# Macaron encoder step on eight cores: another order of work in the first three chunks of the first feed-forward

### Which function is being tuned?

```python
def rms_norm(x, g):
    y = xf * lax.rsqrt(jnp.mean(xf * xf, axis=-1, keepdims=True) + RMS_EPS)
    return y * g
def swiglu(x, w_gate, w_up, w_down):
    return (jax.nn.silu(x @ w_gate) * (x @ w_up)) @ w_down
# D_MODEL 1024, D_FF 2816, SEQ 1024, all in float32
h = x + 0.5 * rms_norm(swiglu(rms_norm(x, ff1_pre_g), ff1_w_gate, ff1_w_up, ff1_w_down), ff1_post_g)
...                       # token mixer
h = h + 0.5 * rms_norm(swiglu(rms_norm(h, ff2_pre_g), ff2_w_gate, ff2_w_up, ff2_w_down), ff2_post_g)
return rms_norm(h, final_g), rows
```

### What does the change do?

The input's first block is loaded as two halves on two semaphores, behind the gains; the splits of chunk 0's A21 weights go behind those of the first block; `input_sums` moves from behind the gate products of chunk 1 to behind its A21 product; chunk 2 runs its seven products in another order and its four down slices after all of them; and the order of copies, splits, gates and hidden tiles on ScalarE, VectorE and GpSimd in chunks 1 and 2 is written anew.

```diff
--- before.py
+++ after.py
@@ -178,7 +178,9 @@
 OPS = list(PRODUCT)
 
 PROGRAM = ["A12", "A11", "A22", 0, "S1", "S2", 1, "S4", "S3", 2, 3]
-SECOND_ORDER = ["A11", "S1", "A12", "S2", "S4", "S3", "A22"]
+
+FIRST_PROGRAM = ["A11", "A12", "S1", "S2", "S4", "S3", "A22", 0, 1, 2, 3]
+SECOND_ORDER = ["A11", "S1", "S2", "S4", "A12", "S3", "A22"]
 HIGH_ORDER = ["A11", "A12", "A22", "S1", "S2", "S4", "S3"]
 LOW_ORDER = ["A11", "A22", "S1", "A12", "S2", "S4", "S3"]
 FIRST_COPIES = ["g0", "g1", "u0", "u1"]
@@ -199,9 +201,14 @@
     return FIRST_SPLITS.index((c, op)) + 1
 
 
+def program(c):
+
+    return PROGRAM if c > FIRST else FIRST_PROGRAM
+
+
 def product_n(c, op):
 
-    return FIRST_PRODUCTS + len(OPS) * (c - FIRST) + [o for o in PROGRAM if o in OPS].index(op) + 1
+    return FIRST_PRODUCTS + len(OPS) * (c - FIRST) + [o for o in program(c) if o in OPS].index(op) + 1
 
 
 def high_n(c, op):
@@ -472,8 +479,8 @@
         setup_v, lam_prod, in_sums, lam_exp, zeroed = (
             sem(n) for n in ("setup_v", "lam_prod", "in_sums", "lam_exp", "zeroed"))
 
-        ones_ready, diag_ready, x_scaled, t_added, op_hi_x, op_lo_x = (
-            sem(n) for n in ("ones_ready", "diag_ready", "x_scaled", "t_added", "op_hi_x", "op_lo_x"))
+        ones_ready, diag_ready, x_scaled, t_added, op_hi_x, op_lo_x, x0_second = (
+            sem(n) for n in ("ones_ready", "diag_ready", "x_scaled", "t_added", "op_hi_x", "op_lo_x", "x0_second"))
         a11_in, a21_in, a12_in, a22_in = (sem(n) for n in ("a11_in", "a21_in", "a12_in", "a22_in"))
         wd_in = [sem("wd_in0"), sem("wd_in1")]
         op_added, op_hi_ready, op_ready, wd_hi, wd_ready, product_done, copied, combined = (
@@ -773,8 +780,9 @@
                     sp.dma_start(flat(vadd), past_v[pair + 1, :, :]).then_inc(vadd_in, 16)
 
             load_a11(0)
-            load_x(0)
             sp.dma_start(gains[:], gains_d).then_inc(gains_in, 16)
+            sp.dma_start(x_raw[:, 0, tile(0)], xT[0, :, tile(0)]).then_inc(x_in[0], 16)
+            sp.dma_start(x_raw[:, 0, tile(1)], xT[0, :, tile(1)]).then_inc(x0_second, 16)
             load_a21(0)
             sp.wait_ge(a11_in, 16)
             load_x(1)
@@ -917,6 +925,8 @@
                 for t in range(NT):
                     if c and (row, k) == (0, 0):
                         pe.wait_ge(copied, copy_n(c - 1, f"{part}{t}"))
+                    if c == 0 and part == "g" and row == 0:
+                        pe.wait_ge(op_lo_x, X_SPLIT_N[f"B1{t + 1}", k])
                     hi, lo = x_operand(f"B{row + 1}{t + 1}", k)
                     last = split3(pe, ps[:, FIRST_BANK[f"{part}{t}"], :], hi_w[:, k, :], lo_w[:, k, :], hi, lo,
                                   start=(row, k) == (0, 0), stop=(row, k) == (1, KH - 1))
@@ -924,7 +934,6 @@
 
             def chunk_0():
                 for k in range(KH):
-                    pe.wait_ge(op_lo_x, X_SPLIT_N["B12", k])
                     for part, op in (("g", "A11"), ("u", "A21")):
                         if k == 0:
                             pe.wait_ge(op_ready, first_n(0, op))
@@ -945,8 +954,8 @@
                         for k in range(KH):
                             last = first_slice(1, part, op, row, k)
                         last.then_inc(product_done, 1)
-                    if part == "g":
-                        input_sums()
+                        if op == "A21":
+                            input_sums()
 
             def down_slice(c, i):
 
@@ -1251,7 +1260,7 @@
             chunk_0()
             chunk_1()
             for c in range(FIRST, HIDDEN):
-                for item in PROGRAM:
+                for item in program(c):
                     if item in OPS:
                         product(c, item)
                     else:
@@ -1384,7 +1393,10 @@
                     act.activation(hi, x_fp32(block, j), ACT.Copy).then_inc(op_hi_x, 1)
                 else:
                     k = x_slice(block, j)
-                    act.wait_ge(x_in[k], 16)
+                    if (block, j) == ("B12", 0):
+                        act.wait_ge(x0_second, 16)
+                    else:
+                        act.wait_ge(x_in[k], 16)
                     act.activation(hi, x_fp32(block, j), ACT.Copy, scale=pre_gain(k)).then_inc(op_hi_x, 1)
 
             def first_high(c, op):
@@ -1420,6 +1432,8 @@
             def copy_out(c, part):
 
                 op = {"g0": "A11", "u1": "S1", "g1": "S2", "u0": "S3"}[part]
+                if c == FIRST and part == "u1":
+                    act.wait_ge(op_ready, low_n(c, "A22"))
                 act.wait_ge(product_done, product_n(c, op))
                 act.activation(h_part(c, part), ps[:, PRODUCT[op][0], :], ACT.Copy).then_inc(copied, 1)
 
@@ -1487,8 +1501,6 @@
             def chunk(c):
                 n = c + 1
                 more = n < HIDDEN
-                if c == 2:
-                    down_high(2, 0)
                 down_high(c, 1)
                 copy_out(c, "g0")
                 if more:
@@ -1517,13 +1529,14 @@
 
             def first_chunks():
                 first_high(0, "A11")
-                first_high(0, "A21")
                 act.wait_ge(gains_in, 16)
                 for j in range(KH):
                     input_hi("B11", j)
                     input_hi("B12", j)
                     if j:
                         input_scale(j - 1)
+                    else:
+                        first_high(0, "A21")
                 first_high(0, "A12")
                 first_high(0, "A22")
                 input_scale(KH - 1)
@@ -1542,37 +1555,59 @@
                     if n == 1:
                         for part in FIRST_COPIES[2:]:
                             first_copy(0, part)
-                    if n == 2:
-                        row_square(6)
-                        row_square(7)
-                    for j in range(KH):
-                        input_hi(block, j)
+                    if n < 2:
+                        for j in range(KH):
+                            input_hi(block, j)
+                row_square(6)
+                row_square(7)
+                op_high(2, "A11")
+                act.wait_ge(sq_ready, NB)
+                for part in FIRST_COPIES[:2]:
+                    first_copy(1, part)
+                for op in SECOND_ORDER[1:5]:
+                    op_high(2, op)
                 act.wait_ge(in_sums, 1)
                 act.activation(lame[:], bank_pairs[1][:, 0, 0:2], ACT.Exp).then_inc(lam_exp, 1)
                 input_root()
                 act.preload_act_table_set(SILU)
-                act.wait_ge(sq_ready, NB)
-                for part in FIRST_COPIES[:2]:
-                    first_copy(1, part)
-                gate_silu(0, 0)
-                gate_silu(0, 1)
-                for op in SECOND_ORDER[:4]:
-                    op_high(2, op)
-                gate_silu(1, 0)
-                hidden_hi(0, 0)
-                gate_silu(1, 1)
-                hidden_hi(0, 1)
-                op_high(2, "S4")
-                op_high(2, "S3")
+                for t in range(NT):
+                    gate_silu(0, t)
                 for part in FIRST_COPIES[2:]:
                     first_copy(1, part)
+                op_high(2, "S3")
                 op_high(2, "A22")
                 for t in range(NT):
+                    gate_silu(1, t)
+                copy_out(2, "g0")
+                for j in range(KH):
+                    input_hi("T4", j)
+                for t in range(NT):
+                    hidden_hi(0, t)
+                copy_out(2, "u1")
+                for q in range(2):
+                    down_high(2, q)
+                copy_out(2, "g1")
+                for t in range(NT):
                     hidden_hi(1, t)
+
+            def chunk_first():
+                c, n = FIRST, FIRST + 1
+                op_high(n, "A11")
+                op_high(n, "A12")
+                gate_silu(c, 0)
+                gate_silu(c, 1)
+                copy_out(c, "u0")
+                for op in ("A22", "S1", "S2", "S4"):
+                    op_high(n, op)
+                for t in range(NT):
+                    hidden_hi(c, t)
+                down_high(n, 0)
+                op_high(n, "S3")
 
             act.preload_act_table_set(LN_EXP)
             first_chunks()
-            for c in range(FIRST, HIDDEN):
+            chunk_first()
+            for c in range(FIRST + 1, HIDDEN):
                 chunk(c)
             act.preload_act_table_set(LN_EXP)
             for step in ACT_BRIDGE:
@@ -1983,13 +2018,10 @@
             def chunk(c):
                 n = c + 1
                 more = n < HIDDEN
-                if c > 2:
-                    add_down(c - 1, 3)
+                add_down(c - 1, 3)
                 gate_sum(c, 0)
                 if more:
                     op_low(n, "A11")
-                if c == FIRST:
-                    down_low(c, 0)
                 down_low(c, 1)
                 add_down(c, 0)
                 if more:
```

(56 more changed lines are left out.)

### What does the profiler show before the change?

How to read it: one execution, slowest core, us unless ns; L and a number is a source line. 1 busy time by engine, 2 the same in 40 slices (tenths; PEclk the granted TensorE clock), 3 DMA queues, 4 the chain that set the end, 5 groups by cost and what they waited for, 6 DMA issues and landing times. The chain is left out here.

```text
span 1166.3 us, 15593 instructions; the slowest of 8 cores (1157.1 to 1166.3 us)
## 1 busy us (share of the span) xinstructions
PE 1119.0 (96%) x6130; PEld 965.4 (83%) x6130; DVE 660.6 (57%) x970; ACT 423.3 (36%) x752; POOL 261.8 (22%) x182
## 2 busy tenths in 40 slices
PE   6889999999999999999999999989999999989996
PEld 5668888888888888888888876778999889889996
DVE  6766666666666666666666489666646444232202
ACT  7843333333333333333333255544545323220001
POOL 0132233332223333333333000222242322000001
PEclk9989999999999999999999999989999999999998
DMA  9411111111111111111111241311211310999940
GB/s 271 129 55 55 55 55 55 55 55 47 53 55 55 55 55 52 47 47 52 48 48 53 85 151 68 115 53 44 89 55 26 106 44 15 307 302 310 289 127 19
DMA packets 48392, 106.53 MB, mean 91 GB/s; under 512 B 5696, under 2 KB 18496, under 8 KB 48192
## 3 DMA queue, kind: packets, MB, share of 16 engines
q1 hardware_dynamic: 48320, 105.54, 29.2%
HBM read 103.39 MB, written 2.13 MB: 90 GB/s over the span
## 5 line engine op out<-in xcount | busy, mean ns | idle before, releaser
L875 PE MATMUL ps<-operands_a,op_hi 128*128 128x512 f32 x352 | 138.2, 392 | 10.5 <-DVE b L1861 10.5
L1832 DVE TENSOR_TENSOR op_lo<-op_sum,op_hi 128x512 fp32r<-128x512 f32 x118 | 90.8, 782 | 97.5 <-POOL op_sum L2435 96.3
L876 PE MATMUL ps<-operands_a,op_hi 128*128 128x512 f32 x352 | 137.6, 391 | 0.0
L877 PE MATMUL ps<-operands_a,op_lo 128*128 128x512 f32 x352 | 137.4, 390 | 0.0
L875 PE MATMUL ps<-hidden_r,wdh 128*128 128x512 f32 x320 | 125.6, 392 | 3.2 <-DVE wdl L1867 3.2
L2441 POOL TENSOR_TENSOR hidden<-hidden,rstd 128x512 f32<-128x512 f32 x44 | 70.2, 1596 | 258.8 <-ACT hidden L1469 258.8
L876 PE MATMUL ps<-hidden_r,wdh 128*128 128x512 f32 x320 | 125.5, 392 | 0.0
L877 PE MATMUL ps<-hidden_r,wdl 128*128 128x512 f32 x320 | 125.5, 392 | 0.0
L1979 DVE TENSOR_TENSOR y<-ps,y 128x1024 f32<-128x1024 f32 x72 | 87.8, 1219 | 53.9 <-PE ps L877 53.9
L1424 ACT ACTIVATE hidden<-ps 128x512 f32<-128x512 f32 x80 | 47.9, 599 | 183.0 <-PE ps L877 181.5
L1069 PE MATMUL ps<-x,wh 128*128 128x512 f32 (+1 forms) x320 | 97.8, 379 | 0.2 <-POOL wl L2465 0.2
(11 more groups left out here) (278 smaller groups left out, 2254.5 us busy)
## 6 DMA issues: line engine op xcount, KB each, us to landing
w<-wg SPq DMA_DIRECT2D x22, 512.0 KB, 8.1
w<-wu SPq DMA_DIRECT2D x22, 512.0 KB, 8.2
w<-wd SPq DMA_DIRECT2D x22, 512.0 KB, 6.1
wd_raw<-wd SPq DMA_DIRECT2D x80, 128.0 KB, 2.3
a_raw<-wg SPq DMA_DIRECT2D x22, 256.0 KB, 3.2
a_raw<-wu SPq DMA_DIRECT2D x22, 256.0 KB, 3.8
op_sum<-wg SPq DMA_DIRECT2D x20, 256.0 KB, 3.3
op_sum<-wu SPq DMA_DIRECT2D x20, 256.0 KB, 2.5
```

The lines of the kernel that those rows point to most:

```text
L875: pe.matmul(out, wa, xa, start=start, stop=False, skip_group_check=True)
L876: pe.matmul(out, wa, xb, start=False, stop=False, skip_group_check=True)
L877: return pe.matmul(out, wb, xa, start=False, stop=stop, skip_group_check=True)
L1832: dve.tensor_tensor(op_lo[:, op_slot(op), :, :], op_fp32(c, op), op_hi[:, op_slot(op), :, :].bitcast(F32), ALU.subtract).then_inc(op_ready, 1)
```

### What were the times without the change?

| what | value |
|---|---|
| time, median of 3 | 1167.68 us (1167.43 to 1319.33) |
| profiled execution, its own time | 1168.45 us |
| its span, slowest core | 1166.3 us |
| spans of the eight cores | 1157.1 to 1166.3 us |
| granted clock, mean, die 0 and die 1 | 0.989 and 0.990 |
| TensorE busy | 1119.0 us, 96% |
| VectorE, ScalarE, GpSimd busy | 57%, 36%, 22% |

### What did the forecast say?

TensorE was taken as the bound, busy 1119 of 1166 us. Savings of 2.0 + 3.2 + 1.4 + 5.4 + 2.6 = 14.6 us, with 1.6 us left for a new wait, took 13 us off 1167.7: 1154.7 us, range 1150.5 to 1160.5.

### Faster or slower?

Change in run time: -1.1%.

The changed kernel took 1154.34 us, median of six executions (1153.06 to 1181.78); the kernel before, beside it, ran between 1166.68 and 1319.33 us. Executions in which a die had a lower clock and took longer are left out of every ratio here, which leaves 1153.06 to 1154.74 us against 1166.68 to 1167.68 us. The ratio is 0.9887, 95% interval 0.9869 to 0.9905: about 13.2 us less. In a second comparison the same kernel gave 0.9888 (0.9866 to 0.9910).

A forecast was written before the change was run, and what follows sets the result against it.

The forecast's parts named there:

- TensorE bounds the later stages and carries the gain through: Stages after the changed part: TensorE bounds them, so the early gain reaches the end, 13 us off 1167.7.
- sums, 3.2 + 1.4 us: Norm's sums after A21's product: 3.2 us of idling for the diagonals saved, about 1.4 us from sums at higher clock.
- a wait behind a root 4 us later: Strongest way to slower: the later root delays the third chunk's hidden tiles, waits drop the clock, ending at 1172 us.
- Start, 2.0 us: First matmul needs only the left half's low part: 2.0 us off, as the second block's load then becomes the limit.
- Third chunk, 5.4 + 2.6 us: Products before down slices: 2.2 + 3.2 us of idling removed, and 12 matmuls at 0.50 clock go from 5.3 to 2.7.
- The allowance of 1.6 us for a new wait: 1.6 us left for a small new wait, as ScalarE's copies now sit behind other work.

### Why the prediction's total came out, and which step of its sum failed

**The cause.** TensorE bounds this kernel, and in the first 90 us it stood still four times and ran at half its clock behind two or three of these stands. The main cause of the gain is the third chunk's new order: all seven products run ahead of the four down slices, and ScalarE copies and splits ahead of the norm's root. The measure used here is the start of the first matmul behind the first feed-forward, on the median core (the marker). The new order alone moves it from 697.3 to 687.2 us, 10.1 of the whole change's 14.2 us. The waits of 2.2 us for A22's low part and 3.2 us for the down weights' low parts go, and with them 12 matmuls at half the clock. In the time it brings about 6 of the 13 us by itself (two executions, 1160.97 and 1161.49 us, against about 1167 us), and without it nothing is gained: new start and late sums on the third chunk's old order gave a ratio of 1.0004 (0.9989 to 1.0018). The late sums bring most of the rest, and only on top of it.

**Total.** The prediction took 13 us off, to 1154.7 us. Measured were 1154.34 us and a ratio of 0.9887, 13.2 us. That TensorE bounds the later stages and carries the gain through was right: from the marker to the end, the median core needed 466.3 us before and 466.5 us after. The 1.0 us between 14.2 at the marker and 13.2 in the time is not placed; the markers are from one execution each, and these two lay 15.4 us apart.

**The step that failed: sums, 3.2 + 1.4 us, taken as a term of its own.** The prediction added up the savings as if each held without the others. Late sums on the third chunk's old order gave nothing (new start and late sums together: ratio 1.0004, 1.1 us at the marker). What the prediction left out is what lies behind the root. The root did not come later there, 52.0 us on the median core against 52.4 us in the kernel before, but of the two products that had run behind it (24 matmuls, 5.4 us each) one now ran ahead. The old order has the copies of the second chunk and the splits of the third behind the root, and they need 9.3 us from its start until the third chunk's first operands are ready. So TensorE had a new wait of 3.6 to 3.7 us on every core, with the lower clock behind it, and the way from the root to the marker was hardly shorter for the missing product (643.7 against 644.4 us). The prediction named a wait behind a root 4 us later only as the way to a slower kernel. In the changed kernel too the root starts at 52.3 us. The new order of ScalarE, with copies and splits ahead of the root, takes the wait away.

With that order the term was right in kind and its size depends on the start. With the sums alone put back the marker moved by 6.0 us: 3.9 us idle and 1.5 us for the sums themselves at the lower clock level (3.19 and 0.58 us against 1.88 and 0.38). With the old start the same step is 3.0 us at the marker (687.2 to 684.2).

**Start, 2.0 us: mis-sized.** The prediction expected the second block's load to be the limit and took 2.0 us. With the start alone put back the marker moved by 1.1 us. The first matmul came 3.0 us earlier, but then about 1.3 us were lost waiting for the right half, which ScalarE started 2.9 us after the left one, and 0.3 us to A21's low part; the DMA share was 0.92 from 5 to 10 us and 1.02 from 10 to 15. With early sums no gain of the start is seen. VectorE starts the diagonals when ScalarE's squares are done, at 45.5 to 47.7 us, and TensorE only gets to them sooner: with early sums and the third chunk's new order, TensorE's waits behind 12 us were 4.0 to 5.9 us with the new start and 0.9 to 4.5 with the old, and both kernels took 0.995 of the kernel before.

**Third chunk, 5.4 + 2.6 us: right.** All three waits behind the start went in the changed kernel, and 25 matmuls ran where there had been 12. With the new order alone the way from the root to the marker shrank from 644.4 to 636.2 us, 8.2 us against the 8.0 predicted. The other 2 us of the 10.1 lie ahead of the root, where TensorE waited less for the diagonals (2.3 against 3.1 us) and the four sums took 1.96 instead of 3.12 us, all on the median core; whether the edit or chance did that, no run shows. How fragile the order is showed when two slices were put back among the products: 9.3 us lost at the marker, ratio 0.9988, by one wait for the hidden tiles (2.8 us), one of 2.6 us and on most cores a third (up to 3.2 us) for VectorE's copies out of PSUM, which its own order has behind later products.

**The allowance of 1.6 us for a new wait: not needed, so the close total is in part luck.** From 12 to 88 us TensorE was busy 75.82 of 76 us on the slowest core; on the eight cores the waits behind 12 us were between 0 and 1.8 us in total. The terms came to 14.6 us and the marker moved by 14.2. Put in one after the other, the new order gave 10.1, the late sums 3.0 and the start 1.1 us at the marker, against 8.0, 4.6 and 2.0: errors that cancel.

**The clock, told from the rows.** Windows of two cores of the same execution of the kernel before, core 0 and then core 6 (length, busy us of each engine, granted clock, DMA share, GB/s). Core 0 idled 5.2 us for the diagonals and 3.2 us for the down weights, core 6 1.5 and 1.6 us:

```profile
50.00:56.00 6.00, 4.60 (x7) 2.08 (x8) 6.00 (x9) 2.14 (x6) 0.17 (x1) 0.50 0.00 1
80.00:86.00 6.00, 5.24 (x12) 4.13 (x13) 2.29 (x3) 0.07 (x1) 1.59 (x1) 0.50 0.00 0
```

```profile
50.00:56.00 6.00, 6.00 (x28) 4.96 (x27) 3.41 (x6) 5.97 (x10) 2.18 (x2) 1.00 0.07 18
80.00:86.00 6.00, 6.00 (x28) 4.99 (x27) 2.49 (x3) 2.33 (x5) 2.16 (x2) 1.00 0.01 3
```

From 80 to 86 us TensorE does 12 matmuls on core 0 and 28 on core 6. The window from 50 us holds the long fp32 sums on core 0 and not on core 6, so its counts can't be compared; the four sums took 3.75 us on core 0 and 1.95 us on core 6. The Trainium skill, "TensorE: Matmul & The Clock Gate", Part 1, has the clock fall with idleness and come back with work, and allows for it to turn out differently from run to run. The trace agrees: core 0's clock was 0.50 behind the idling and 0.94 from 86 to 92 us, and with the third chunk's new order alone two cores of one execution both waited 2.6 us for the diagonals and then took 3.33 and 1.96 us for the four sums. Core 0 reached the marker at 700.8 us, core 6 at 690.9 us; the changed kernel's eight markers lie within 2.0 us, where they had lain within 9.9 us.

### What carries over to other kernels?

Where one engine bounds the kernel and its neighbours work in written orders, savings on separate waits do not simply add: before moving a producer later, list what stands behind its consumer on the next engine, and move what does not need it ahead of it. An earlier start gains little where the engine then waits at the next fixed deadline (here the squares). Count a wait on TensorE with the matmuls at the lower clock behind it, and on all cores, since the slowest one sets the time.

### What did the runs show of the hardware that was not expected?

- The same program waits differently long on its eight cores, and the same wait costs differently much. In the kernel before the cores idled 0.4 to 5.2 us for the same diagonals and differed by 9.9 us at 697 us; without the waits they differ by 2.0 us. Behind equal waits of 2.6 us the same four sums took 1.96 us on one core and 3.33 us on another.
- Short waits can be enough to lower the clock: one of 2.8 us, with slices among the products, gave a granted clock of 0.77 from 68 to 74 us on one core and 1.00 on another.
- Chips differ: on one the kernel before took about 1177 us, in the other comparisons about 1167 us; the traces of the kernels that ran on it show a granted clock of 0.89 to 0.90 behind 1000 us in place of 0.95, and 1.00 from 112 to 690 us as on the others.
